# Gathers of expert rows with out-of-range indices for unfilled slots

## The diff under test

Once the counts are known, VectorE marks for each partition (slot number) and expert whether the slot lies at or beyond the expert's count, multiplies the mark by 65536 and adds it to the gather index of that slot. The gather has a bounds check of 5119 and skips what lies beyond it, so a skipped slot keeps the row that was in `xb`. A slot number for each partition is made at the start. The scatter of result rows already skips such slots, since their table entry is 1024.

```diff
@@ constants, written once by GpSimd @@
+        slot = const("slot", [P, 1])
...
+        empty = nxt("empty", EXPERTS)
...
+            nc.gpsimd.iota(slot[:, :], pattern=[[0, 1]], base=0, channel_multiplier=1,
                            allow_small_or_imprecise_dtypes=True).then_inc(fixed, 1)
@@ count_blocks, VectorE @@
                 link(V.tensor_scalar(ctl_f[:, 2:18], ctl_f[:, 2:18], float(EXPERTS - 1), None, ALU.min))
-                V.tensor_copy(control[:, :], ctl_f[:, :]).then_inc(control_ready, 1)
+                V.tensor_scalar(empty[:, :], counts, slot[:, 0:1], FAR, ALU.is_le, MUL)
+                link(V.tensor_copy(control[:, :], ctl_f[:, :]))
+                V.tensor_tensor(source[:, 0:EXPERTS].bitcast(i32), source[:, 0:EXPERTS].bitcast(i32), empty[:, :], ADD).then_inc(
+                    control_ready, 1)
```

More of the change, by code:

```diff
@@ L547, in _ @@
             nc.gpsimd.iota(level_base[:, :], pattern=[[P * EXPERTS, EXTRA]], base=P * EXPERTS, channel_multiplier=EXPERTS,
+                           allow_small_or_imprecise_dtypes=True)
+            nc.gpsimd.iota(slot[:, :], pattern=[[0, 1]], base=0, channel_multiplier=1,
                            allow_small_or_imprecise_dtypes=True).then_inc(fixed, 1)
```

## The computation

```python
def hierarchical_moe(h, ...):                 # N = 1024 tokens, D = 1024, 32 experts, TOP_K = 2
    ...                                       # two experts and two gates for each token
    counts = jnp.zeros((N_EXPERTS,), jnp.int32).at[e_flat].add(1)
    padded = (counts + EXPERT_BLOCK - 1) // EXPERT_BLOCK * EXPERT_BLOCK        # EXPERT_BLOCK = 128
    ...
    row_tok = jnp.full((R,), N, jnp.int32).at[dest].set(tok_flat[order])       # N: an unfilled slot
    rows = hf_pad[row_tok].reshape(n_blocks, EXPERT_BLOCK, D)                  # row N is zero
    def expert_block(args):
        xb, e = args
        return (jax.nn.silu(xb @ w_gate[e]) * (xb @ w_up[e])) @ w_down[e]
    y_rows = lax.map(expert_block, (rows, block_expert)).reshape(R, D)
    y = jnp.zeros((N + 1, D), hf.dtype).at[row_tok].add(y_rows * row_gate[:, None])
    return y[:N].reshape(B, T, D)
```

## Where the time went without the edit

| what | value |
|---|---|
| time, median of 3 | 1278.99 us (1277.87 to 1280.42) |
| time of the profiled execution | 1281.39 us |
| span of the profiled execution | 1279.5 us |
| granted TensorE clock, mean | 0.965 |
| TensorE matmul busy | 1199.0 us (94%) |
| VectorE busy | 871.0 us (68%) |
| ScalarE busy | 735.0 us (57%) |
| GpSimd busy | 300.1 us (23%) |
| mean DMA rate over the span | 227 GB/s |

### Profiler output for the unedited kernel

The page is one execution under the profiler, slowest core; times in us unless marked ns, Lnnn a source line. Parts: engine busy times, 40 slices in busy tenths (PEclk is TensorE's granted clock), DMA queues, the critical chain, the costliest instruction groups (busy, mean ns, idle before and its releaser), DMA issues.

```text
span 1279.5 us, 17670 instructions
## 1 busy us (share of the span) xinstructions
PE 1199.0 (94%) x6172; PEld 981.8 (77%) x6172; DVE 871.0 (68%) x985; ACT 735.0 (57%) x894; POOL 300.1 (23%) x255
## 2 busy tenths in 40 slices
PE   4999999999999978999978999999999999999993
PEld 3897787877777757777867888888788888888883
DVE  5721112277556694577668999888889888888881
ACT  4532222366455663223245887887778777877770
POOL 3300000010000064033232333334344232223210
PEclk9999999999999976999978999999999999999997
DMA  7155522010000302266639999999999999999971
GB/s 254 43 182 197 178 110 107 17 51 17 17 18 17 116 33 99 94 208 235 255 132 386 369 380 382 378 374 368 371 371 382 370 381 372 380 366 392 378 269 15
DMA packets 67828, 289.89 MB, mean 227 GB/s; under 512 B 12577, under 2 KB 19762, under 8 KB 43202
## 3 DMA queue, kind: packets, MB, share of 16 engines
q1 hardware_dynamic: 51538, 238.30, 48.9%
q0 software_dynamic: 10864, 32.05, 9.3%
q10 hardware_dynamic: 5376, 18.88, 3.8%
HBM read 242.79 MB, written 48.25 MB: 227 GB/s over the span
## 4 chain that ended last, share of the span: by engine, by line
PE 66%; DMA 18%; DVE 6%; ACT 5%; issue 3%; SPq 0%; ACTq 0%; POOL 0%; POOLq 0%; DVEq 0%
DMA raw<-in_expert_w_up 18%; PE banks L742 17%; PE banks L744 16%; PE banks L743 16%; PE banks L882 4%; DVE ew_l L1523 3%; PE banks L849 3%; ACT ew_h L1415 3%; PE banks L866 2%; PE banks L970 1%; DVE tails L1626 1%; PE banks L1062 1%; PE banks L929 1%; PE banks L915 1%; DMA x_in<-in_x 1%
## 5 line engine op out<-in xcount | busy, mean ns | idle before, releaser
L1523 DVE TENSOR_TENSOR ew_l<-raw,ew_h 128x2048 fp32r<-128x2048 f32 x192 | 437.9, 2290 | 68.2 <-ACT ew_h L1415 66.0
L1415 ACT ACTIVATE ew_h<-raw 128x2048 fp32r<-128x2048 f32 x192 | 368.0, 1919 | 125.6 <-DMA raw<-in_expert_w_up 54.2
L742 PE MATMUL banks<-ew_h,xb_h 128*128 128x512 f32 x512 | 204.8, 400 | 14.4 <-DVE xb_l L1523 7.2
L744 PE MATMUL banks<-ew_h,xb_l 128*128 128x512 f32 x512 | 201.5, 394 | 0.0
L743 PE MATMUL banks<-ew_l,xb_h 128*128 128x512 f32 x512 | 201.5, 394 | 0.0
L1626 DVE TENSOR_TENSOR_SCAN tails<-tails 128x512 f32<-128x512 f32 (+3 forms) x96 | 103.2, 1117 | 63.8 <-ACT tails L1310 63.7
L742 PEld LDWEIGHTS banks<-ew_h,xb_h 128*128 128x128 f32 x512 | 97.5, 190 | 37.5 <-issue 17.8
L742 PE MATMUL banks<-win_h,u_h 128*128 128x512 f32 (+1 forms) x320 | 121.9, 381 | 0.1
L743 PE MATMUL banks<-win_l,u_h 128*128 128x512 f32 (+1 forms) x320 | 118.5, 370 | 0.0
L744 PE MATMUL banks<-win_h,u_l 128*128 128x512 f32 (+1 forms) x320 | 118.4, 370 | 0.0
L744 PEld LDWEIGHTS banks<-ew_h,xb_l 128*128 128x128 f32 x512 | 97.4, 190 | 20.9
(11 more groups left out here) (239 smaller groups left out, 2033.9 us busy)
## 6 DMA issues: line engine op xcount, KB each, us to landing
raw<-in_expert_w_gate SPq DMA_DIRECT2D x64, 1024.0 KB, 12.2
raw<-in_expert_w_up SPq DMA_DIRECT2D x64, 1024.0 KB, 8.5
raw<-in_expert_w_down SPq DMA_DIRECT2D x64, 1024.0 KB, 12.8
rows_dram<-zero_rows ACTq DMA_DIRECT2D x8, 2048.0 KB, 7.6
win_raw<-in_w_in SPq DMA_DIRECT2D x16, 512.0 KB, 5.1
x_in<-in_x SPq DMA_DIRECT2D x8, 512.0 KB, 9.6
raw<-in_w_out SPq DMA_DIRECT2D x4, 1024.0 KB, 6.0
h_row<-in_x SPq DMA_DIRECT2D x8, 512.0 KB, 6.5
```

The lines of the kernel that those rows point to most:

```text
L742: mm(ps, lh, rh, start=start, stop=False)
L744: return mm(ps, ll, rh, start=False, stop=stop)
L1415: A(ew_h[slot % SPLIT][:, :], raw[raw_slot][:, :], ACT.Copy).then_inc(ew_h_ready, 1)
L1523: return V.tensor_tensor(dst, src, high.bitcast(fp32), SUB)
```

## On the chip

New time over old: 0.9964, so close to no change.

| kernel | median, us | ratio to before, 95% interval |
|---|---|---|
| before, timed beside it | 1278.97 (6 runs) | |
| after the change | 1273.98 (1272.05 to 1276.87, 6 runs) | 0.9964 [0.9947, 0.998] |

The change makes the kernel faster by 4.6 us, with an interval of 2.6 to 6.8 us (the ratio applied to 1278.97 us). The profiled execution after took 1275.61 us, with a span of 1273.8 us.

The account below looks back on a forecast made before the run. The prediction took full DMA queues in the weight stream as the mid-stage bound, with TensorE's pace as floor. Skipped rows worth 4.4 to 6.8 us, less a sixth and mostly hidden VectorE work, gave about 4.5 us less: 1274.5 us, range 1271 to 1278.5.

Parts of the forecast that it names:

- the weight stream sets the pace in the middle of the stage: Later in the expert stage, weight-piece wait, high split and low split form the chain, 18.47 us from one turn to the next.
- what leaves the DMA queues comes off the path: Where DMA engines are full, removed bytes save time: 1.6 MB costing 4.4 us at 362 GB/s, up to 6.8 us.
- The sum: Skipped-row savings, less about a sixth and slight VectorE cost, come to about 4.5 us less for the kernel.
- an estimated 386 rows are empty: Expert-stage gathers from 700 to 1260 us: 4226 packets, less about 1984 for scatters and 1856 needed, leave 386 rows, 1.6 MB.
- TensorE's 17.75 us a block is the floor: In the expert stage, savings stop at TensorE's pace of 17.75 us a block, leaving room for 0.7 us a block.
- about a sixth of the gain is lost: The last few gathers fall after the weight stream stops setting the pace, losing about a sixth of the row saving.
- the added VectorE work costs half a microsecond, mostly hidden: Two VectorE operations and one more wait precede weight splits: about half a microsecond, mostly hidden by later weight waits.
- The rival, that a skipped slot costs DMA time as a filled one does: In the gathers, skipping saves nothing and VectorE's half microsecond remains: 1279.5 us, within the no-change band, which had chance 0.22.

## Review

### Why the prediction was right, and what it had not seen

The cause of the measured gain is shown: it is the skipping. With all the added instructions and tiles but the mark multiplied by 0, so that every row still moves, the kernel took 1279.33 us, with a ratio to the kernel before of 1.0004 [0.9988, 1.002]; with the mark it took 1273.98 us, 0.9964 [0.9947, 0.998]. The expert stage, from the transposes of block 2 to those of block 31, took 527.32 us before, 529.34 us with the mark at 0 and 523.80 us after. TensorE's clock is not the cause: from 700 to 1240 us the granted clock was 1.00 before and after.

*That the weight stream sets the pace in the middle of the stage, and that what leaves the DMA queues comes off the path.* Right in sign and size. The prediction was 1274.5 us, in a range of 1271 to 1278.5. Over the span, 431 packets of 4 KB became packets under 512 B, 1.77 MB in all. At the 374 GB/s of the stretch from 850 to 1120 us, which is the same before and after, that is 4.7 us; measured were 4.6 us, with an interval of 2.6 to 6.8 us. The sum did not ask what rows saved early are worth, while TensorE still sets the pace. The first nine intervals of the stage took 17.75 us each before and after; the tenth took 18.34 us before and 17.75 us after, so TensorE kept its own pace for one block more. How much of the gain the early rows brought was not parted from the rest.

*That an estimated 386 rows are empty.* Near: 431 for all 30 gathers, where the estimate was for 29 and rested on mean counts.

*That TensorE's 17.75 us a block is the floor.* Right: when the gathers moved no row at all (the blocks then computed on old rows), the stage took 515.81 us against 29 times 17.75, or 514.75, and the kernel 1264.61 us.

*That about a sixth of the gain is lost, since the last gathers come after the weights have stopped setting the pace.* This step failed. TensorE had not come back to its own pace of 17.75 us a block: the last blocks took 18.05 us each before and 17.85 us after, and from 1144 to 1231 us before, ScalarE still waited 8.2 us in all for pieces of `in_expert_w_up`. So those blocks gained 0.2 us each instead of nothing. By what path is not shown, as the profile names nothing that TensorE's extra pauses there waited for. The sixth that was taken off was 0.7 us of the 4.4 us by bytes.

*That the added VectorE work costs half a microsecond, mostly hidden.* The size is right: the next weight split started 0.57 us later. Whether it was hidden can't be read from the medians: the run with all of it and no skipping lies 0.04% above the kernel before, with an interval of 0.12% down to 0.2% up.

*The rival, that a skipped slot costs DMA time as a filled one does.* It falls with the run that skipped all 2368 slots, reached TensorE's pace and took 1264.61 us. A skipped slot does leave a packet, but a cheap one for the DMA engines: from 850 to 1120 us the 3120 packets of queue 0 took 8.5% of the 16 engines' time in that run, against 13.4% for 3037 packets with the mark multiplied by 0. What it costs the kernel was not measured, since the runs with most of them were all bound by TensorE.

What the prediction had not seen is that the limit it took as given, full DMA engines at 362 GB/s, or 374 in the middle of the stage, comes from the shape of the gathers. With gathers that always cover 128 slots, and none skipped, the kernel moves 6.0 MB more and takes 1266.91 us, 0.992 [0.9897, 0.9944] of before; the DMA engines then run at 400 GB/s, which is what TensorE's pace asks for, and ScalarE's waits for weights are gone. It isn't the branch on GpSimd that went away with it: with the branch kept and 128 slots in each arm the kernel took 1266.16 us, 0.9899 [0.9859, 0.9939] of before. With no branch and slots 0 to 63 alone, so that only 1920 rows moved and rows beyond the 64th were left out, it took 1274.31 us, 0.9967 [0.9943, 0.999] of before, at 375 GB/s and with waits for weights again. So bytes priced the rows well only because the change left the form of the gathers alone; the same sum for the wide gathers gave 16 us more, and the kernel took about 10 us less.

Why a narrow gather is worse for the weights beside it was not settled by a run. The Trainium skill, page "SBUF — State Buffer", section "Door 1: The DMA port swizzle", states that partitions 0 to 63 reach only 8 of the 16 ports by which DMA writes SBUF, the even ones, so that a tile of 64 partitions gets no more bandwidth than one of 32. The runs agree in direction: 375 GB/s with destinations in partitions 0 to 63, 399 to 400 with all 128, the weights being written to all 128 in each. That ports are the cause is argued, not shown, as no view here tells one port from another; how the rows of a gather are dealt out to the 16 DMA engines is a rival that no run tested. Whether the skipped rows helped by their bytes or by fewer meetings at busy ports is open too: the sum by bytes lies near the measured 4.6 us, but no run parts the two.

### What to carry to other kernels

Where a chain of waits runs through a stream of loads, first price small traffic beside it by its bytes at the rate of that stretch, and cap the gain at the pace of the next limit; here that gave 4.7 us of 4.6. But treat the rate itself as something that the shape of the other traffic sets: the gathers cut to 64, 96 or 128 slots to save bytes cost more than gathers of all 128. And a busy share near 1 says little about room: from 850 to 1120 us the DMA engines showed 1.01 before, at 374 GB/s with the weights setting the pace, and still 1.00 with every slot skipped, at 369 GB/s with TensorE setting it. Test a saving by data alone, with every instruction kept, so that chance ahead of the stage and moved instructions drop out.

### What was not expected of the hardware

- A slot that the gather's bounds check skips leaves a packet under 512 B: the count of packets stayed at 67828, while the small ones rose from 12577 to 13008.
- With gathers of 128 slots the DMA engines moved 400 GB/s instead of 374 (850 to 1120 us), with 1472 more rows in all, and the kernel was faster.
- With 128 slots covered and the unfilled ones skipped, the kernel took 1264.08 us; with them moved, 1266.91 us. Both run at TensorE's pace, 515.80 and 514.85 us for the stage, so in that form there is little left for skipping to save.
- Single profiles of kernels of the same median (the kernel before, and the change with its mark multiplied by 0) reached the gathered transposes of block 2 at 703.16 and 697.67 us, though both gather the same rows. The cause is open.
